# Start of an eight-core decoder layer: another split of the first loads over two queues, products without use among the first statistics, and another place for the conv diagonals

**Trace summary.** How to read it: one execution, slowest core, us unless ns; L and a number is a source line. 1 busy time by engine, 2 the same in 40 slices (tenths; PEclk the granted TensorE clock), 3 DMA queues, 4 the chain that set the end, 5 groups by cost and what they waited for, 6 DMA issues and landing times.

```text
span 1210.4 us, 18260 instructions; the slowest of 8 cores (1200.3 to 1210.4 us)
## 1 busy us (share of the span) xinstructions
PE 1142.0 (94%) x6036; PEld 529.4 (44%) x6036; DVE 718.9 (59%) x1323; ACT 468.5 (39%) x803; POOL 98.6 (8%) x182
## 2 busy tenths in 40 slices
PE   3899999999999999999999999999999899999995
PEld 0455555454444434444444444444444343444442
DVE  2466657544235676767574787764434566675944
ACT  4334442123434345453414444312344444444112
POOL 1001001011000000001010010101100001010110
PEclk9999999999999999999999999999999999999998
DMA  8543444649211239537255556754921135444553
GB/s 183 105 90 70 79 84 100 106 69 162 45 25 29 50 56 227 105 70 110 48 87 102 121 115 147 128 134 79 179 35 19 18 53 85 90 86 85 79 96 139
DMA packets 36859, 111.63 MB, mean 92 GB/s; under 512 B 3616, under 2 KB 13984, under 8 KB 36000
## 3 DMA queue, kind: packets, MB, share of 16 engines
q0 software_dynamic: 31584, 88.62, 43.1%
q1 hardware_dynamic: 4752, 20.78, 5.0%
q10 hardware_dynamic: 432, 1.07, 0.3%
HBM read 190.67 MB, written 8.39 MB: 164 GB/s over the span
## 4 chain that ended last, share of the span: by engine, by line
PE 80%; DMA 6%; DVE 6%; issue 4%; ACT 3%; DVEq 0%; POOL 0%; SPq 0%; ACTq 0%; POOLq 0%
PE psall L589 37%; PE psall L872 13%; PE psall L1005 10%; PE psall L601 5%; PE psall L1276 4%; DMA w_sb<-wf 3%; PE psall L835 3%; PE psall L554 2%; PE psall L710 2%; DMA w_sb<-wm 2%; DMA x_sb<-xs 1%; DVE w_sb L380 1%; PE psall L1160 1%; DVE x_sb L1388 1%; PE psall L1161 1%
## 5 line engine op out<-in xcount | busy, mean ns | idle before, releaser
L589 PE MATMUL psall<-hq_sb,w_sb 128*128 128x512 bf16 x1248 | 284.0, 379 | 2.2 <-DVE w_sb L380 1.5
L589 PE MATMUL psall<-ht_sb,w_sb 128*128 128x512 bf16 x936 | 215.9, 379 | 7.1 <-DVE w_sb L380 7.1
L380 DVE TENSOR_TENSOR w_sb<-w_sb 128x512 bf16<-128x512 bf16 (+1 forms) x456 | 175.7, 413 | 24.1 <-DMA w_sb<-wf 5.1
L589 PEld LDWEIGHTS psall<-hq_sb,w_sb 128*128 128x128 bf16 x1248 | 120.6, 98 | 152.9 <-issue 11.8
L520 DVE TENSOR_TENSOR u_sb<-psall,u_sb 128x512 f32<-128x512 f32 x156 | 107.2, 690 | 115.6 <-PE psall L589 106.5
L363 POOL DMA_DIRECT2D w_sb<-wf x148 | 82.8, 561 | 959.9 <-DVE a_sb L531 300.8
L547 ACT ACTIVATE sq_sb<-x_sb 128x512 bf16<-128x512 f32 x112 | 68.1, 627 | 200.1 <-DVE x_sb L721 145.8
L589 PEld LDWEIGHTS psall<-ht_sb,w_sb 128*128 128x128 bf16 x936 | 89.8, 98 | 118.7 <-issue 15.1
L517 ACT ACTIVATE u_sb<-psall 128x512 f32<-128x512 f32 x156 | 93.1, 597 | 121.2 <-PE psall L589 104.0
L1005 PE MATMUL psall<-hq_sb,w_sb 128*128 128x512 bf16 x544 | 125.7, 384 | 6.5 <-DMA w_sb<-wm 3.5
L872 PE MATMUL psall<-a_sb,w_sb 128*128 128x512 bf16 x528 | 122.4, 379 | 1.9 <-DVE x_sb L721 1.7
(11 more groups left out here) (100 smaller groups left out, 922.0 us busy)
## 6 DMA issues: line engine op xcount, KB each, us to landing
w_sb<-wf POOLq DMA_DIRECT2D x128, 512.0 KB, 6.7
w_sb<-wm POOLq DMA_DIRECT2D x16, 768.0 KB, 15.6
outT<-x_sb SPq DMA_DIRECT2D x16, 512.0 KB, 3.6
w_sb<-wf POOLq DMA_DIRECT2D x20, 384.0 KB, 7.9
x_sb<-xs SPq DMA_DIRECT2D x2, 2048.0 KB, 19.9
x_sb<-xs SPq DMA_DIRECT2D x6, 512.0 KB, 14.6
eb_sb<-biasT SPq DMA_DIRECT2D x2, 1024.0 KB, 6.6
mk_sb<-maskT SPq DMA_DIRECT2D x2, 1024.0 KB, 11.9
```

Source lines behind the costliest of these rows:

```text
L380: S.op("dve", lambda e: e.tensor_tensor(out=w[:, o, 0:c], in0=w[:, i0, 0:c], in1=w[:, i1, 0:c], op=op), reads=[w.k(i0, slice(0, c)), w.k(i ...
L589: inst = e.matmul(ps[b], lhsT=w[:, wi, c * 128:(c + 1) * 128], rhs=h_op(which, c)[0], start=(start and c == 0), stop=(c == 3), skip_group_ ...
```

**Starting point.**

| | before |
|---|---|
| median of 3 runs | 1214.1 us |
| lowest and highest | 1212.32 and 1322.02 us |
| profiled execution: time, span | 1211.93 us, 1210.4 us |
| spans of the 8 cores | 1200.3 to 1210.4 us |
| granted TensorE clock of the cores | 0.992 to 0.995 |
| TensorE matmul busy | 1142.0 us (94%) |
| VectorE busy | 718.9 us (59%) |
| ScalarE busy | 468.5 us (39%) |
| TensorE's share of the chain that ended last | 80% |

**Computes.**

```python
D_MODEL, BATCH, SEQ, D_FF = 1024, 2, 8192, 2816

def rms_norm(x, g):
    x32 = x.astype(jnp.float32)
    inv = lax.rsqrt(jnp.mean(x32 * x32, axis=-1, keepdims=True) + EPS)
    return (x32 * inv * g.astype(jnp.float32)).astype(x.dtype)

def swiglu(h, w_gate, w_up, w_down):
    return (jax.nn.silu(h @ w_gate) * (h @ w_up)) @ w_down

def layer(x):
    x = x + 0.5 * swiglu(rms_norm(x, ffn1_norm), w_gate1, w_up1, w_down1)
    h = rms_norm(x, mix_norm)
    q, k, v, u, gate_b, gate_c = jnp.split(h @ w_in, IN_SPLITS, axis=-1)
    attn = sliding_window_sink_attention(q, k, v, sinks, rel_table)
    conv = gate_b * causal_short_conv(gate_c * u, conv_w)   # width 3, depthwise
    x = x + jnp.concatenate([rms_norm(attn, ga), rms_norm(conv, gc)], -1) @ w_out
    x = x + 0.5 * swiglu(rms_norm(x, ffn2_norm), w_gate2, w_up2, w_down2)
    return rms_norm(x, final_norm)
```

**Change tried.** Three edits. (1) Of the eight loads of x for the first stage (512 KB each), the odd quarters of both tiles now go through ScalarE's queue; before, only tile 0's odd quarters did, and SyncE's queue had six. (2) In the first statistics, after each group of two products with the squares, TensorE does products of the ones with the ones, 128x128, into a free bank: 12 after each of the four groups of tile 0, 24 after each of the four groups of tile 1. Nothing reads them. (3) `setup2` (a cast of the identity and four entries that make the conv's twelve diagonal matrices) moves from behind the halo's norm to behind the activation sum `h_sums()[3]`, and the weight sums of the first seven-product pair (`ahead(nlead)`) move ahead of the plain products of pair 1, tile 1.

```diff
@@ ffn, the plain lead @@
                 plain_t(1, *get(1), 0)
                 halo_gu(0, *get(0))
                 fin_pair(0)
+                ahead(nlead)
                 plain_t(1, *get(1), 1)
                 bg.extend(h_sums()[3:4])
-                ahead(nlead)
+                setup2()
                 halo_gu(1, *get(1))
                 fin_pair(1)
@@ the first loads @@
         for t in range(2):
             for i in range(4):
                 toks.append(load(x0[:, t, 2 * i:2 * i + 2, :].rearrange("p a b -> p (a b)"), x_d[0, t][:, i * 1024:(i + 1) * 1024],
-                                 xsem[4 * t + i], x0.k(t, slice(2 * i, 2 * i + 2)), "act" if t == 0 and i % 2 == 1 else "sp"))
+                                 xsem[4 * t + i], x0.k(t, slice(2 * i, 2 * i + 2)), "act" if i % 2 == 1 else "sp"))
@@ the first statistics @@
-        def norm_full(x, t, b, step=8):
+        def norm_full(x, t, b, step=8, fill=0):
             for k0 in range(0, 8, step):
                 for kc in range(k0, k0 + step):
                     sq_row(x, kc, t)
                 norm_mm(t, b, range(k0, k0 + step))
+                if fill:
+                    warm(fill)
             r = next_rs()
             rstd_of(b, width(t), 1.0 / D, r)
             return r
 
+        def warm(n):
+            def f(e):
+                for _ in range(n):
+                    inst = e.matmul(ps[5][:, 0:128], lhsT=ones[:], rhs=ones[:], start=True, stop=True)
+                return inst
+            S.op("pe", f, reads=[ones.k()], writes=[PB(5)])
+
         for t in range(2):
-            r = norm_full(x0, t, 6 + t, 2)
+            r = norm_full(x0, t, 6 + t, 2, (12, 24)[t])
             for kc in range(8):
                 h_mul(x0, kc, t, G_FFN1, r)
         bg.extend(h_sums()[:3])
@@ lead_mid_first @@
             rh = norm_full(None, "h", 6)
             for kc in range(8):
                 later(("h", "h"), lambda kc=kc: h_mul(None, kc, "h", G_FFN1, rh))
-            setup2()
```

**Effect.** Change in run time: +0.49%.

The changed kernel took 1219.4 us (median) against 1214.0: slower, ratio 1.0049 with a 95% interval of 1.0037 to 1.0060, that is 4.5 to 7.3 us on 1214. In some executions of either kernel one die ran at a lower granted clock (0.82 to 0.84 where the changed kernel took 1420 us) and took longer; every ratio here leaves those out and is taken against executions of the kernel before that ran beside it.

The account below looks back on a forecast made before the run. The prediction took the loads to set the pace at the start, with TensorE's work before 29.77 us free. Weights 0 to 1, products 0.5 to 3 and diagonals 0 gave +0.5 to +3, likeliest +1.5 on 1214.1: 1215.5 us, range 1210 to 1220.

Parts of the forecast that it names:

- The forecast's own sum: Whole kernel: +0.5 to +3 us, likeliest +1.5 on 1214.1, giving 1215.5 us.
- products without use behind tile 1's groups of squares: TensorE at the start: tile 1's four groups take at least 7 us instead of 4.13; 0.5 to 3 us lost.
- The split of x over two queues: Loads at the start: weights 0 to 1 us later, as the gate may come later but less of x competes.
- The diagonals: VectorE at the first seven-product pair: six sums (2.7 us) leave, diagonal entries (2.5 us) come; no gain, the wait only moves.
- The likeliest case: Whole kernel: +1.5 us on 1214.1, that is 1215.5 us.
- The rival named: Start: x lands evenly, gate opens 3 us sooner, TensorE at speed, some sums' wait gone: 1209 us; no separate chance given.

**Why the prediction was right, and where its size was off.**

The forecast was a little slower, 1215.5 us (1214.1 and 1.5 make 1215.6) in a range of 1210 to 1220; 1219.4 was measured. The direction and the main place were right, the size three to four times too small: +1.5 us was forecast, +5.4 measured (medians). The forecast's own sum ended at +3 us, that is 1217; that 1219.4 still lies in the range is luck, for nothing in the sum accounts for the upper end of it.

**The main cause is the products without use behind tile 1's groups of squares.** The forecast said that they would hold up the first useful products by 0.5 to 3 us. With the products alone put into the kernel before, the time rose by a ratio of 1.0024 (1.8 to 3.9 us), and the first product with the FFN's gate weights moved from 24.60 to 28.98 us (means of 8 cores), while the up weights, which TensorE needs next, came 1.0 us later. With only tile 0's 48 products the ratio was 1.0003 (0.9993 to 1.0013): those fall into TensorE's waits for x. Tile 1's 96 stand in TensorE's order directly ahead of the work on the path; on the slowest core of the run with the products alone the first 24 even ran at a granted clock of 0.50, 2.77 us instead of 1.50. This step of the forecast held, at its upper end. What a TensorE at speed could have won was small: on the slowest core of before, the slow gate products were hidden by the wait for the up weights (2.82 us of products, then 1.29 us of waiting). The forecast took that wait for the kernel's. Four of the eight cores of before had none: there the up weights were in when the gate products ended, and nothing put ahead of these products was hidden.

**The split of x over two queues was mis-sized.** The forecast took the weights to be 0 to 1 us later; in the changed kernel the first weight load was issued 2.2 us later and the up weights were in 3.1 us later (means of 8 cores). Alone, the split gave a ratio of 1.0012 (0.2 to 2.5 us). The weight loads wait for one load of x, SyncE's fourth before and ScalarE's third with the split. The reasons given, that the same six loads of x would be in at that point and that less of x would be left to compete, did not carry. By the landing times in the traces (means of 8 cores) SyncE's fourth load of before landed at 16.6 us as the sixth of the eight; SyncE's last two followed at 17.9 and 19.1. With the split alone ScalarE's third landed at 18.9 as the seventh, behind SyncE's fourth at 18.6. So to wait for SyncE's fourth again does not help: with the split and that wait, the first weight load still came at 19.18 us, against 17.21 before and 19.53 with the split alone, and the ratio was 1.0024. The split brought no more bytes a second: 247 GB/s between 10 and 20 us on the slowest core before, 238 on the slowest core with the split alone, and the last of x landed at 20.2 us instead of 19.1.

```profile
10.00:20.00 10.00, 3.24 (x7) 0.41 (x6) 0.00 (x0) 4.16 (x8) 1.70 (x3) 1.00 0.83 247
```

```profile
10.00:20.00 10.00, 3.48 (x8) 0.41 (x6) 0.00 (x0) 3.58 (x7) 0.00 (x0) 1.00 0.87 238
```

These are the windows of before and of the split alone (us; busy us of TensorE, its weight loads, VectorE, ScalarE, GpSimd; granted clock, DMA share, GB/s). The Trainium skill, "DMA: Bandwidth & Descriptors", section "Issuing engines are not separate DMA queues", says that transfers started from different engines interleave on the same 16 DMA engines; the two rates agree. And less of x left over did not speed the weights: from the first weight load to the up weights took 9.7 us before and 10.0 with the split. Why tile 0's last quarter, too, landed 1 us later with the split (16.6 instead of 15.6 us, means) is open.

**The diagonals: the wait moved, as forecast, but what stands behind it was left out.** The third edit has VectorE make the conv's diagonal matrices later, among the sums of weights that TensorE's first seven-product pair waits for. The forecast expected no gain, since the diagonals merely take the sums' place ahead of that pair's seventh product; it indeed starts as far behind the preceding halo block as before (8.8 against 8.7 us). But TensorE's two waits of 0.74 and 1.53 us became one of 2.54, and behind it the granted clock fell on five of the eight cores (twelve products in 4.0 to 4.4 us instead of 2.75), 1.05 us in the mean. With ten products put into that wait no core slowed, though a gain in time is not shown (ratio to before 1.0040, 1.0027 to 1.0053, against 1.0049). Alone, the new order gave 1.0006 (0.9997 to 1.0015), not clear of zero, and 0.7 us (0.2 to 1.2) in the mean of the eight cores. The Trainium skill, "TensorE: Matmul & The Clock Gate", section "What's actually happening", says that an array that was idle of late is throttled to half its clock; this case's traces agree on some cores only: in the run of the new order alone four of the eight slowed behind the same wait (0.62 on the slowest core, behind 2.53 us) and four did not.

**The sum failed in its size.** The terms were 0 to 1, 0.5 to 3 and 0; measured alone they are 1.5, 2.9 and 0.7 us, 5.1 together, against 5.9 by the ratio of all three. The likeliest case was set near the low end, as if late weights and a late TensorE would hide each other. They nearly added up: the first product on the second pair of weight blocks (tile 0, pair 1) came 2.1 us later with the split, 2.9 with the products and 4.65 with the whole change. The traces, one execution of each kernel, show two parts of that: with the whole change tile 1's groups of squares started 0.5 us later on TensorE than with the products alone (21.3 against 20.85 us), because the split also delays tile 0's last quarter; and from there to the first gate product it took 8.95 us instead of 8.1, with the first group of 24 slow on seven of the eight cores instead of five. Whether that last difference is the split's doing or chance is open. The rival named, that the weight loads start 3 us sooner and the kernel takes 1209 us, did not happen: they started 2.2 us later.

**What to carry to other kernels.**

Products that only keep TensorE busy belong where it waits anyway and must end before the wait does: 48 in the waits for x cost nothing measurable; with another 96 directly ahead of useful work the cost was some 2.9 us. Before loads are spread over more queues, ask which load the next stage waits for: here the skewed split had that load in 2 us earlier than the even one. When one wait replaces two, look at what TensorE's clock does behind it, not only at when the wait ends.

**What the runs showed of the hardware that was not expected.**

Behind the same wait of 2.5 us the granted clock fell on some cores and not on others of the same execution (five of eight in the changed kernel, four of eight with the new order alone); behind the waits of 0.75 and 1.53 us that the kernel before has there, no core slowed. The first halo block, behind a wait of 2.3 us on every core, shows the same spread: 1.95 to 3.50 us in the kernel before.

With the same eight loads of x on two queues, four and four instead of six and two, the rate was no higher (238 against 247 GB/s on the slowest cores), but the order of landing changed: the second quarter of tile 1 came at 18.9 instead of 16.6 us, behind the third.
